# Hybrid attention trunk on eight cores: compression ahead of the second v unit, and the sparse heads' biases spread in device memory before they are loaded

### What does this kernel compute?

```python
def compress(kv, pos_emb, w1, w2):
    idx = jnp.arange(n_cmp)[:, None] * CMP_STRIDE + jnp.arange(CMP_LEN)[None, :]
    blocks = kv[:, idx] + pos_emb[:, None, :]
    flat = blocks.transpose(0, 1, 3, 2, 4).reshape(b, n_cmp, hkv, CMP_LEN * dh)
    return jax.nn.gelu(flat @ w1) @ w2
...
for layer in range(DEPTH):                      # DEPTH = 1
    h = rms_norm(x, norm_mix[layer])
    proj = h @ w_in[layer] + b_in[layer]
    q_a, k_c, v_c, k_s, v_s, k_w, v_w, g_a, q_b, k_b, v_b = split_columns(proj)
    o_a = nsa_attention(...)                    # 16 heads: window, selected and compressed branch, gated
    o_b = swa_sink_attention(...)               # 16 heads: window 128 with sinks
    x = x + jnp.concatenate([o_a, o_b], axis=-1) @ w_out[layer]
    h = rms_norm(x, norm_ffn[layer])
    x = x + (jax.nn.silu(h @ w_gate[layer]) * (h @ w_up[layer])) @ w_down[layer]
return rms_norm(x, norm_final)
```

### What does the change do?

The compression, with both its block steps and all four `cmp` units, is moved from behind the second and third v unit to ahead of the second v unit. Three output units are placed between the block steps and the `cmp` units (the kernel before had one output unit within each of the first two v units), and one output unit less follows among the attention steps. The biases of the sparse heads (2 MB) are first spread from the table into a scratch tensor in device memory by two transfers, issued right behind the load of the second v unit's weights; the later load into the on-chip memory is then two transfers that read rows of 8 KB (4 heads of 512) instead of 2 KB rows from the table.

```diff
-OUT_AMONG = [(10, 2), (11, 1)]
-OUT_AFTER = {0: 2, **{n: 1 for n in (6, 7, 8, 9, 11, 12, 14, 15, 17, 18)}}
+OUT_AMONG = {}
+OUT_BLOCKS = 3
+OUT_AFTER = {0: 2, **{n: 1 for n in (6, 7, 8, 11, 12, 14, 15, 17, 18)}}
...
             steps.append(("v_tile", (i - 10, t)))
             if i == 10 and t < 2:
                 attend(6 + t, swa)
-            if (i, t) in OUT_AMONG:
+            for _ in range(OUT_AMONG.get((i, t), 0)):
                 out()
-            if i == 11 and t in (1, 3):
-                steps += [("blocks", t // 2), ("split", 12 + t // 2)]
-            if (i, t) == (11, 3):
+            if (i, t) == (10, 3):
+
+                steps += [("blocks", 0), ("blocks", 1)]
+                for _ in range(OUT_BLOCKS):
+                    out()
                 unit("cmp", 0, 0)
                 unit("cmp", 0, 1)
                 steps.append(("gelu", 0))
-            if (i, t) == (12, 0):
+                unit("cmp", 1, 0)
                 steps.append(("turn_hidden", 0))
-            if (i, t) == (12, 1):
-                unit("cmp", 1, 0)
                 unit("cmp", 1, 1)
-                steps += [("gelu", 1), ("compressed", 0)]
-            if (i, t) == (12, 3):
+                steps += [("compressed", 0), ("gelu", 1)]
+            if (i, t) == (11, 0):
                 steps.append(("turn_hidden", 1))
-            if (i, t) == (13, 0):
-                steps.append(("compressed", 1))
+            if (i, t) == (11, 1):
+                steps += [("compressed", 1), ("split", 12)]
+            if (i, t) == (11, 3):
+                steps.append(("split", 13))
...
+    bias_dram = nc.dram_tensor("bias_scratch", [P, 8, SEQ], F32)
+
...
                     sp.wait_ge(unit_done, done_at("kv", 2, 1))
-                    for r in range(2):
-                        sp.dma_start(bias[HEAD_DIM * r:HEAD_DIM * (r + 1), :, :], bass.AP(
-                            tab_dram, r * TAB, [[1, OWN], [2 * TAB, 8], [1, SEQ]])).then_inc(bias_in, 16)
+                    sp.wait_ge(bias_spread, 32)
+                    for j in range(2):
+                        sp.dma_start(bias[:, 4 * j:4 * j + 4, :], bias_dram.ap()[:, 4 * j:4 * j + 4, :]).then_inc(bias_in, 16)
...
                 sp.dma_start(slot(load)[0:n_rows, 0:n_cols], src).then_inc(raw_in[PLACE[load]], 16)
+                if load == ("w", KV_AT[11]):
+
+                    for r in range(2):
+                        sp.dma_start(bias_dram.ap()[HEAD_DIM * r:HEAD_DIM * (r + 1), :, :], bass.AP(
+                            tab_dram, r * TAB, [[1, OWN], [2 * TAB, 8], [1, SEQ]])).then_inc(bias_spread, 16)
```

More of the change, by code:

```diff
@@ L533, in build @@
         own_in, bias_in, bias_b_in, masks_added = (sem(n) for n in ("own_in", "bias_in", "bias_b_in", "masks_added"))
+        bias_spread = sem("bias_spread")
         eps_made = sem("eps_made")
```

### What does the profiler show before the change?

How to read it: one execution, slowest core, us unless ns; L and a number is a source line. 1 busy time by engine, 2 the same in 40 slices (tenths; PEclk the granted TensorE clock), 3 DMA queues, 4 the chain that set the end, 5 groups by cost and what they waited for, 6 DMA issues and landing times.

```text
span 665.1 us, 6040 instructions; the slowest of 8 cores (656.5 to 665.1 us)
## 1 busy us (share of the span) xinstructions
PE 524.7 (79%) x2550; PEld 254.2 (38%) x2550; DVE 130.4 (20%) x249; ACT 114.9 (17%) x206; POOL 14.4 (2%) x28
## 2 busy tenths in 40 slices
PE   2799999999999999999997656666666666555663
PEld 2588665677778744533331111111111111111111
DVE  1796311134390064320000000000000000000001
ACT  2762221145210245411010000000000100000000
POOL 0000020000005000000000000000000000000000
PEclk9999899999999999999999999999999999999998
DMA  7959999982459999999999999999999999999991
GB/s 129 338 187 306 327 296 320 350 290 74 158 142 318 333 337 339 343 339 338 342 339 345 324 338 343 337 341 345 339 338 341 334 345 343 337 343 331 337 351 56
DMA packets 30950, 201.45 MB, mean 303 GB/s; under 512 B 3483, under 2 KB 4507, under 8 KB 7372
## 3 DMA queue, kind: packets, MB, share of 16 engines
q1 hardware_dynamic: 30924, 201.08, 91.0%
HBM read 200.49 MB, written 0.58 MB: 302 GB/s over the span
## 4 chain that ended last, share of the span: by engine, by line
DMA 47%; PE 44%; DVE 4%; ACT 2%; SPq 2%; issue 1%; DVEq 0%; ACTq 0%
PE bank L1071 42%; DMA raw<-w_down 20%; DMA raw<-w_ff 10%; DMA raw_hi<-w_ff 5%; DMA raw_x2a<-w_ff 5%; DMA raw_kv<-w_ff 5%; PE bank L1251 2%; DMA raw<-x_t 2%; DVE w_lo L877 1%; SPq L600 1%; ACT w_hi L699 1%; DVE inverse L897 1%; DVE x_lo L857 0%; SPq L606 0%; ACT x_hi L676 0%
## 5 line engine op out<-in xcount | busy, mean ns | idle before, releaser
L1071 PE MATMUL bank<-raw,act 128*64 128x512 f32 x304 | 72.0, 601 | 26.4 <-DMA raw<-w_ff 26.4
L1071 PE MATMUL bank<-x_lo,w_hi 128*128 128x512 f32 (+1 forms) x160 | 63.1, 394 | 15.8 <-DVE w_lo L870 14.7
L1071 PE MATMUL bank<-x_hi,w_lo 128*128 128x512 f32 (+1 forms) x160 | 61.2, 382 | 0.0
L1071 PE MATMUL bank<-x_hi,w_hi 128*128 128x512 f32 (+1 forms) x160 | 61.0, 381 | 0.0
L1071 PEld LDWEIGHTS bank<-raw,act 128*64 128x64 f32 x304 | 19.5, 136 | 74.2 <-DMA raw<-w_ff 45.3
L1071 PE MATMUL bank<-raw,h_last 128*64 128x512 f32 x128 | 31.0, 605 | 17.4 <-DMA raw<-w_down 17.4
L877 DVE TENSOR_TENSOR w_lo<-raw,w_hi 128x2048 fp32r<-128x2048 f32 x13 | 29.8, 2291 | 70.0 <-ACT w_hi L699 70.0
L1071 PEld LDWEIGHTS bank<-x_lo,w_hi 128*128 128x128 f32 x160 | 31.9, 200 | 25.3 <-DVE w_lo L870 15.1
L699 ACT ACTIVATE w_hi<-raw 128x2048 fp32r<-128x2048 f32 x13 | 24.9, 1914 | 68.4 <-DMA raw<-w_kv 31.5
L1047 DVE TENSOR_TENSOR h_last<-silu,bank 128x256 f32<-128x256 f32 x7 | 3.0, 421 | 171.1 <-ACT silu L822 171.1
L816 ACT ACTIVATE rows<-bank,small 128x512 f32<-128x512 f32 x11 | 7.6, 687 | 158.8 <-PE bank L1071 158.8
(11 more groups left out here) (217 smaller groups left out, 566.1 us busy)
## 6 DMA issues: line engine op xcount, KB each, us to landing
raw<-w_ff SPq DMA_DIRECT2D x38, 1024.0 KB, 33.1
raw<-w_down SPq DMA_DIRECT2D x20, 1024.0 KB, 33.9
raw<-w_q SPq DMA_DIRECT2D x16, 1024.0 KB, 16.8
raw<-w_out SPq DMA_DIRECT2D x12, 1024.0 KB, 14.3
raw<-w_kv SPq DMA_DIRECT2D x11, 1024.0 KB, 12.8
raw_hi<-w_ff SPq DMA_DIRECT2D x7, 1024.0 KB, 33.8
raw_kv<-w_ff SPq DMA_DIRECT2D x7, 1024.0 KB, 33.5
raw<-w_cmp SPq DMA_DIRECT2D x4, 1024.0 KB, 11.7
```

The lines of the kernel that those rows point to most:

```text
L1071: return nc.tensor.matmul(dst, lhs, rhs, start=start, stop=stop, skip_group_check=True)
```

### How long did it take before?

| what | before |
| --- | --- |
| time, median of 3 runs | 666.02 us (665.11 to 692.84) |
| profiled execution | 666.9 us, span 665.1 us |
| spans of the 8 cores | 656.5 to 665.1 us |
| TensorE busy | 524.7 us (79%) |
| VectorE, ScalarE, GpSimd busy | 130.4, 114.9, 14.4 us |
| DMA | 201.45 MB, mean 303 GB/s |
| chain of waits, share | DMA 47%, TensorE 44%, VectorE 4% |
| rate in slices 9 to 14 of 40 | 290, 74, 158, 142, 318, 333 GB/s |
| rate in slices 15 to 39 | 324 to 351 GB/s |

### What did the forecast say?

The prediction took the saturated weight stream as the bound, with the dip ahead of about 200 us deciding the end. Of 17.5 us lost, 6.5 and 2.5 remain: 8.5 us less, 657.5 us, range 653.5 to 664.

### Faster or slower?

Slower: a run takes 0.62% more time than it did.

| what | before | after |
| --- | --- | --- |
| time of the profiled execution | 666.9 us | 669.87 us |
| span of the slowest core | 665.1 us | 668.1 us |
| ratio of the times, 95% interval | 1 | 1.0062 [1.0032, 1.0092] |
| the same on another chip | 1 | 1.0061 [1.0046, 1.0077] |
| TensorE busy | 524.7 us | 527.2 us |

The changed kernel is slower by 0.6%, some 4 us; a gain of 8.5 us was forecast. (Only undisturbed executions are compared in this document, as medians and ratios of all executions mix in ones in which a whole die ran at a lower clock.)

A forecast was written before the change was run, and what follows sets the result against it.

The forecast's parts named there:

- What bounds the end: Weight stream from about 200 us on: saturated, never pausing, so the bytes still to come when it fills up set the end.
- the dip: Three windows before about 200 us: 2.7, 1.4 and 1.9 MB lost against 340 GB/s, some 17.5 us; 6.5 us before 177 remain.
- The step that failed: Load queue from 177 to 201 us: places go sooner, eleven units of 3.1 us are issued, stream busy to about 212.
- The ceiling: Near 265.65 to 273.95 us: no place freed for 8.3 us, only about three units (9 us) waiting; an earlier stream hits this.
- TensorE's idle time: At the block operations: VectorE needs 16 us, three output units cover 7, leaving 1 to 2 us of new TensorE idle.
- The biases: Bias load at 8 KB rows: meets a short queue near 212 us, lands near 222, before first use near 228.
- strongest way to the slower side: Biases land after 235 us behind a full queue; masks and sparse scores wait, stream starves: about 670 us; slower by over 2%: 0.04.
- The spreading: Spreading of 2 MB in device memory: falls into the idle time after 150 us and costs nothing.

### Why was the prediction wrong?

**What bounds the end.** The forecast took it that the weight stream is saturated from about 200 us on and that only the bytes moved by then count. That held in the changed kernel, whose windows of 10 us from 200 to 650 us all move 302 GB/s or more. Without the hold that the next paragraph tells of, the stream did pause once more. With nothing added to the kernel before but a wait that holds three loads back for 16 us, TensorE stayed busy from 180 to 240 us and the kernel took 1.46% more [1.0126, 1.0166], 9.7 us for three units of 3.1 us. The Trainium skill, page "DMA: Bandwidth & Descriptors", section "Specifications", gives about 358 GB/s as the limit of device memory for one core; the trace's 324 to 351 GB/s in the slices after the dip agree with a stream at its limit.

**The step that failed.** The forecast had eleven loads issued from 177 to 201 us, each as its place came free. The main cause of the slowdown is that they were not, but came in one burst at the end of that time: the kernel after issues nothing from 176.6 to 192.36 us, as SyncE stands for 15.7 us at a load whose place, `kv_c`, is freed by the second block step, while the three output units free three ring places behind it in the list. The rate from 180 to 190 us was 18 GB/s instead of the 203 of before. These windows set side by side show it, first of the kernel before and then of the kernel after (the last two columns are the busy share of the DMA engines and the rate in GB/s):

```profile
150.00:176.00 26.00, 26.00 (x138) 18.70 (x138) 10.38 (x24) 11.79 (x27) 0.00 (x0) 1.00 0.21 76
176.00:193.00 17.00, 17.00 (x75) 12.21 (x72) 13.16 (x12) 2.16 (x2) 0.00 (x0) 1.00 0.54 186
193.00:200.00 7.00, 7.00 (x34) 6.05 (x33) 6.90 (x7) 3.34 (x3) 0.00 (x0) 1.00 0.83 153
193.00:240.00 47.00, 45.56 (x223) 34.08 (x223) 15.09 (x29) 10.87 (x23) 10.33 (x16) 1.00 0.99 302
```

```profile
150.00:176.00 26.00, 26.00 (x138) 19.43 (x137) 9.38 (x18) 12.05 (x24) 0.00 (x0) 1.00 0.70 158
176.00:193.00 17.00, 14.16 (x58) 8.86 (x57) 15.84 (x16) 0.00 (x0) 0.00 (x0) 0.90 0.18 63
193.00:200.00 7.00, 7.00 (x35) 6.03 (x35) 0.00 (x0) 0.76 (x2) 0.00 (x0) 1.00 0.84 233
193.00:240.00 47.00, 43.25 (x205) 34.70 (x204) 5.89 (x6) 7.07 (x9) 3.40 (x5) 1.00 0.97 313
```

Before, 2.0 + 3.2 = 5.1 MB were moved from 150 to 193 us; after, 4.1 + 1.1 = 5.2 MB, of which 2.1 MB are the spreading (203.55 against 201.45 MB in all). So the kernel after stands 2.1 MB or 6.1 us behind at 193 us: two weight units, four issued from 150 to 192 us before against two after. Part of it comes back, since the kernel before loads its biases in 2 KB rows from 192.69 us on: from 193 to 240 us the kernel after moves 0.5 MB more, 1.5 us of stream. Where both kinds of rows met a full queue, the 8 KB rows saved 2.7 us. That leaves 3.4 to 4.6 us; measured are 4.1 us (0.61% to 0.62% on two chips). The hold was taken away by listing the second block step behind the output units, with the same work on every engine: the kernel went from 1.0061 to 0.9983 of the kernel before. The biases also landed earlier in that run; that the hold by itself is paid in full is what the wait added to the kernel before shows.

**The ceiling.** The forecast saw that a stream that runs ahead would run into a lack of places, but put it at 265 to 274 us, after a gain of 9 us. It came at 230 to 250 us: without the hold, no place is freed from 227.9 to 239.7 us, and the stream drops to 216 and 270 GB/s, 5.7 us lost. So even with the queue in the right order, the change as a whole was worth 0.2%, with an interval that reaches 1.0003, and not the 8.5 us forecast. The places that come free at 239.7 us wait for the last v unit. From the end of the last k tile, which lets a load go in both kernels, to these places it takes 73.2 us (166.50 to 239.73), where the kernel before takes 67.5 us (164.31 to 231.81). Three rows account for these 5.7 us: one output unit more ahead of the last v unit (1.8 us), TensorE's new idle time (2.84 us) and slower `cmp` products (15.90 us busy instead of 14.13); they add up to 6.4 us, and where 0.7 us were won was not looked into. Where the forecast had put the ceiling, from 260 to 280 us, the stream without the hold ran at 342 and 344 GB/s.

**The size of the dip.** The forecast left 6.5 us of it ahead of 177 us and gave 69 GB/s as the rate there. That is the mean from 170 to 180 us; from 170 to 177 us nothing was moved, which is 7 us of stream. The term was right to 0.5 us, and did not make the miss.

**TensorE's idle time.** 1 to 2 us were expected at the block steps; it was 2.84 us, because the three output units took 5.4 us and not 7. The granted clock in the window was 0.83 on average: after the idle time some `cmp` products ran at the lower of the two levels (1.2 GHz), the longest 634 ns against 379 ns. In the changed kernel no row shows that this cost time at the end, as the stream stayed full behind it; without the hold it is part of the ceiling above.

**The biases.** They were to land near 222 us ahead of their use; they landed at 236.5, behind the ten loads that were let go from 192.36 to 201.3 us. The forecast's strongest way to the slower side was built on this, and its time (670 us) is close to the measured one, but not for its reason: it said the stream would starve, and the stream ran at 342 and 339 GB/s from 230 to 250 us while TensorE waited. The chain of waits of the kernel after does run through the bias load, for 22.87 us, but that alone does not show that the late biases cost time: the weight stream beside them stayed full. Loading the biases later still, in the kernel without the hold, left the time at 665.2 us, between the 664.65 and 666.02 us without the delay; that is one execution, with a delay of 3.5 us at the first sparse scores, so this part is argued more than shown.

**The spreading.** It was forecast to cost nothing, and no run contradicts it: it ran in the idle time after 150 us (184 and 226 GB/s in the two windows from 150 to 170 us, against 92 and 107 before). The changed order without it and with the 2 KB rows took 672.84 us in a single execution, beside 663.18 and 665.33 us of the kernel before on the same chip: 1.3% more, where the changed kernel has 0.6% more. Whether the spreading alone makes the kernel before faster stays open: 662.37 us once, beside 663.18 and 665.33 us.

### What carries over to other kernels?

Where one queue issues its loads in list order, a place that comes free early helps only if no load ahead of it in the list waits for a later one. After each change of the order of work, look at the order in which the places are freed in time, across all engines, and not at the order of steps in the program: here one step moved in a list was worth 0.8%. A gap in a stream that never pauses later costs its full bytes at the end (three units held: 9.7 us), while an idle compute engine next to a full stream costs nothing, as long as it does not free the places of the next loads too late.

### What was not expected of the hardware?

The load of overlapping 2 KB rows from a small table costs more stream than its bytes. With the queue full the 16 DMA engines were busy (share 1.07) in a window that moved only 212 GB/s in the kernel with the held queue, and over the four windows around it 0.9 MB less was moved than over the four with 8 KB rows. With equally busy DMA engines (0.83 and 0.84) the kernel before moved 153 GB/s from 193 to 200 us, during its bias load, and the kernel after 233 GB/s, with weights alone. The Trainium skill, page "DMA: Bandwidth & Descriptors", section "Specifications", has transfers of 512 B and more at line rate, by which both loads would take the same time; the measured 2.7 us speak otherwise for this load. Which of its features counts, the shorter rows or that the rows overlap in a small piece of memory, was not separated.
